# Hybrid decoder layer: another order of work in the last half of the mixers and behind it

### Which function is being tuned?

```python
h   = rms_norm(x, norm_mix)
q_a, k_a, v_a, q_r, f_r, i_r, g_r = split(h @ w_in)
att = rms_norm(sliding_window_sink_attention(rope(q_a), rope(k_a), v_a), att_out_gain)   # window 128
rec = rms_norm_per_head(hgrn2_chunkwise(q_r, f_r, i_r)) * hg_out_gain * silu(g_r)        # chunks of 64
x   = x + concat(att, rec) @ w_out
x   = x + CrossAttn(rms_norm(x), rms_norm(mem))      # 4 heads, 256 memory tokens
x   = x + (silu(gate) * up) @ w_down                 # gate, up from rms_norm(x)
y   = rms_norm(x, norm_final)
```

### Which lines change?

Four places of the order are changed; no instruction is added, removed or changed.

1. VectorE: in half 7 the eight norm chunks leave slots 4 to 8. They run in one piece behind the half, followed by the four `att_scale(6, ...)`, ahead of the additions of `wout(2, 4)` and `(2, 5)`. `att_scale(6)` no longer alternates with the updates of item 15, and `att_scale(7)` moves from behind the copies of `xb(1)` to directly behind the updates of item 15.
2. ScalarE, half 7: `hg_exp(14)` and `swa_exp(14, 1)` go ahead of the copy of slot 3; `att_root(6)` goes ahead of slot 5 and `swa_den(14)`.
3. TensorE, behind the half: `att_sum(7)` and `hg_U(15)` go ahead of `x_scores(0)`.
4. ScalarE, behind the half: `att_root(7)` goes ahead of `x_exp(0)`.

```diff
 (pe_program, behind the halves)
     hg("g", 15)
+    att_sum(7)
+    hg_U(15)
     x_scores(0)
-    hg_U(15)
     hg_O(14)
     xb(0)
     hg_O(15)
     xb(1)
-    att_sum(7)
     hg_SS(14)
 (act_program, half)
         swa_exp(n0, 0)
-        slot(hi, 3)
-        hg_exp(a)
-        swa_exp(n0, 1)
+        if hi < 7:
+            slot(hi, 3)
+            hg_exp(a)
+            swa_exp(n0, 1)
+        else:
+            hg_exp(a)
+            swa_exp(n0, 1)
+            slot(hi, 3)
         slot(hi, 4)
         hg_exp(b)
         swa_exp(n1, 0)
+        if hi == 7:
+            att_root(hi - 1)
         slot(hi, 5)
         swa_den(n0)
-        if hi > 0:
+        if 0 < hi < 7:
             att_root(hi - 1)
         swa_exp(n1, 1)
 (act_program, behind the halves)
     hg_silu("g", 15)
+    att_root(7)
     x_exp(0)
...
     xb_copy(1)
-    att_root(7)
     xb_copy(2)
 (dve_program, half: the same in slots 4, 5, 6 and 8)
-        if hi != 1:
+        if hi not in (1, 7):
             half_norm(hi, ALL[0:2])
 (dve_program, behind the halves)
+    half_norm(7, ALL)
+    for hh in range(4):
+        att_scale(6, hh)
     wout(2, 4)
     wout(2, 5)
...
     hg_am(15)
-    for k in range(4):
-        hg_rec(15, 2 * k, 2 * k + 2)
-        att_scale(6, k)
+    hg_rec(15, 0, 8)
+    for hh in range(4):
+        att_scale(7, hh)
     hg_og(14)
     xb_copy(0)
     hg_og(15)
     xb_copy(1)
-    for hh in range(4):
-        att_scale(7, hh)
     xb_copy(2)
```

### What does the profiler show before the change?

How to read it: one execution, slowest core, us unless ns; L and a number is a source line. 1 busy time by engine, 2 the same in 40 slices (tenths; PEclk the granted TensorE clock), 3 DMA queues, 4 the chain that set the end, 5 groups by cost and what they waited for, 6 DMA issues and landing times.

```text
span 993.1 us, 17269 instructions; the slowest of 8 cores (985.5 to 993.1 us)
## 1 busy us (share of the span) xinstructions
PE 940.0 (95%) x5270; PEld 456.9 (46%) x5270; DVE 480.4 (48%) x872; ACT 426.8 (43%) x767; POOL 153.3 (15%) x311
## 2 busy tenths in 40 slices
PE   3888999999999889999999999999999999999996
PEld 1444575455455334344444444444444444444444
DVE  4168678597666764356464121343221343211377
ACT  3488877877778556455553111000111000111343
POOL 4113343223313241000011000000000000000000
PEclk9889999999999999999999999999999999999998
DMA  7995398553461773200127232221222221000026
GB/s 154 174 212 136 60 139 233 104 86 109 102 107 34 137 137 58 43 1 1 21 38 128 49 44 43 32 36 29 43 43 32 42 38 29 1 1 1 1 110 230
DMA packets 41558, 74.88 MB, mean 75 GB/s; under 512 B 3968, under 2 KB 9856, under 8 KB 41344
## 3 DMA queue, kind: packets, MB, share of 16 engines
q0 software_dynamic: 25488, 45.82, 30.1%
q1 hardware_dynamic: 15984, 27.96, 8.7%
HBM read 109.48 MB, written 9.44 MB: 120 GB/s over the span
## 4 chain that ended last, share of the span: by engine, by line
PE 86%; DVE 5%; issue 3%; ACT 2%; DMA 1%; SPq 0%; DVEq 0%; ACTq 0%; POOL 0%; POOLq 0%
PE PS L923 30%; PE PS L502 15%; PE PS L448 12%; PE PS L806 6%; PE PS L592 5%; PE PS L893 4%; PE PS L461 3%; PE PS L424 2%; DVE H L1310 1%; PE PS L696 1%; DVE X L1707 1%; DMA X<-xT 1%; PE PS L714 1%; PE PS L535 1%; PE PS L722 1%
## 5 line engine op out<-in xcount | busy, mean ns | idle before, releaser
L923 PE MATMUL PS<-HTF,W 128*128 128x512 bf16 x1408 | 305.0, 379 | 0.7 <-DVE HTF L1310 0.7
L923 PEld LDWEIGHTS PS<-HTF,W 128*128 128x128 bf16 x1408 | 137.7, 98 | 167.3 <-issue 1.6
L1275 ACT ACTIVATE GS<-PS 128x512 f32<-128x512 f32 x88 | 52.5, 597 | 345.6 <-PE PS L923 345.6
L1728 POOL DMA_DIRECT2D W<-wu x174 | 93.0, 553 | 573.4 <-PE PS L923 188.2
L1680 DVE TENSOR_TENSOR HID<-PS,GS 128x512 bf16<-128x512 f32 x88 | 60.9, 692 | 232.8 <-PE PS L923 232.3
L448 PE MATMUL PS<-H,W 128*128 128x512 bf16 x576 | 141.3, 391 | 9.8 <-DVE H L1310 6.6
L1397 DVE TENSOR_TENSOR X<-PS,X 128x512 f32<-128x512 f32 x96 | 66.3, 691 | 95.4 <-PE PS L502 59.2
L502 PE MATMUL PS<-HID,W 128*128 128x512 bf16 x480 | 103.9, 379 | 0.0
L448 PEld LDWEIGHTS PS<-H,W 128*128 128x128 bf16 x576 | 54.5, 100 | 75.7 <-issue 23.6
L502 PEld LDWEIGHTS PS<-HID,W 128*128 128x128 bf16 x480 | 47.0, 98 | 56.6
L806 PE MATMUL PS<-H,W 128*128 128x512 bf16 x256 | 60.1, 386 | 2.6 <-DVE H L1310 2.6
(11 more groups left out here) (137 smaller groups left out, 1017.9 us busy)
## 6 DMA issues: line engine op xcount, KB each, us to landing
W<-wu POOLq DMA_DIRECT2D x158, 256.0 KB, 5.1
X<-xT SPq DMA_DIRECT2D x12, 1024.0 KB, 13.3
yT<-X SPq DMA_DIRECT2D x6, 1024.0 KB, 4.3
W<-wu POOLq DMA_DIRECT2D x16, 224.0 KB, 3.4
X<-xT SPq DMA_DIRECT2D x8, 256.0 KB, 8.4
yT<-X SPq DMA_DIRECT2D x8, 256.0 KB, 2.4
T<-pos SPq DMA_DIRECT2D x4, 256.0 KB, 6.8
MEMX<-memT SPq DMA_DIRECT2D x1, 1024.0 KB, 33.2
```

What stands on the lines that cost most here:

```text
L923: mm = pe.matmul(M.PS[pb][:, :], lhsT=w[:, c * 128:(c + 1) * 128], rhs=M.HTF[g][:, c, :], start=c == 0, stop=c == 7)
L1728: pool.dma_start(out=dst, in_=M.wu[unit_of(key), :, 0:n]).then_inc(*T["w%d" % s].tick())
```

### How long did it take before?

| | us |
|---|---|
| median of 3 runs | 994.01 |
| the profiled execution | 994.1 |
| its span, slowest core (core 5) | 993.1 |
| spans of the other cores | 985.5 to 992.1 |
| TensorE busy (core 5) | 940.0 |
| VectorE busy | 480.4 |
| ScalarE busy | 426.8 |
| GpSimd busy | 153.3 |

### What did the forecast say?

TensorE's stops were the bound, with VectorE overfull in half 7 and idle behind it; afterwards VectorE's queue bounds the stretch. Core 5's span 993.1 − 3.9 − 4.7 = 984.5, plus 1.2, plus 1.0 gives 986.7 us, range 984.0 to 991.0.

### Faster or slower?

Run time went down by 0.8%.

The changed kernel takes 986.32 us (median of 5 runs) against 993.84 us of the kernel before beside it; the ratio is 0.992, with a 95% interval of 0.9903 to 0.9937. The profiled execution took 986.46 us.

What follows compares the result with a forecast made beforehand.

Steps and rivals of the forecast that it cites:

- 3.9 us sooner: Half 7: TensorE goes on with item 14's projection g at 334.7 instead of 338.58.
- ScalarE's chain as the next bound: End of half 7: ScalarE's roots, denominators and copies are next to end TensorE's wait; last copy at 332.6.
- a stop of 0.8 us left: Ahead of item 14's projection g: TensorE still waits 0.8 us instead of 1.93.
- The chain of 21.6 us along VectorE's queue: Behind half 7: VectorE's instructions from 335.1 to the first cast of `xb(0)` sum to 21.6 us, ending at 356.7.
- TensorE's own work from the projection g to `xb(1)`: Behind half 7: TensorE alone needs 18.7 us from 334.7, until 353.4, leaving some 3 us in hand.
- 1.3 us in one term: From `xb(1)` to `x_scores(1)`: 1.3 us of slow clock is lost from the old 9.6 us; 6.4 remain.
- the slower rival: Rival D, behind half 7: the low clock stays and TensorE becomes the bound; 1005 us, chance 0.03.
- the 8.6 forecast: Behind half 7, core 5: `x_scores(1)` starts at 363.2 instead of 371.80, 8.6 us sooner.
- the allowance for the loads: Sum: 1.2 us added to core 5's span of 984.5 for the slowest of eight cores, giving 985.7.
- B: Rival, behind half 7: DMA becomes the bound, loads land when they did before; 990.4 us, chance 0.20.
- C: Rival: half 7 isn't shortened, another wait replaces the two removed; only 4.7 us behind it come; 989.4 us, chance 0.09.
- D: Rival, 334 to 357: granted clock falls to 0.50 and stays, `x_scores(1)` 11 us later; 1005 us, chance 0.03.

Runs made afterwards that it cites:

- g6: Changed kernel with seven norm chunks in VectorE's gaps of half 7 and the X group 3 load issued once xo 5 has landed; 986.93 us, ratio 0.9923.
- u1: Changed kernel with the eight norm chunks put back in slots 4, 5, 6 and 8 of half 7; 989.04 us, ratio 0.9944.
- u3: Changed kernel with the state products of item 15 put back behind `x_scores(0)`; 990.69 us, ratio 0.9961.
- v1: Changed kernel with the eight norm chunks behind half 7 cut to 256 of their 512 tokens; 986.58 us, ratio 0.9941.
- d2: Changed kernel with GpSimd issuing units xo 2, 3 and 4 ahead of the state scalings of item 14; 990.96 us, ratio 0.9975.

### Why the prediction came out as it did

The forecast was 986.7 us and the measurement 986.32, but not every step behind it held, and part of the closeness is luck: the same kernel took 989.01 when it was measured again.

**Half 7.** The prediction put item 14's projection g 3.9 us sooner, with ScalarE's chain as the next bound and a stop of 0.8 us left. Measured behind item 15's value projection it moved from 22.88 to 18.99: 3.89 us, with 0.60 left. The root and the exchange were worth 0.78 and 0.98 when undone alone.

**Behind the half.** Predicted were 356.8 for `xb(1)` and 363.2 for `x_scores(1)`; measured 356.37 and 363.04 on a core that had arrived 0.35 sooner. The chain of 21.6 us along VectorE's queue, made of durations of the kernel before, was right to 0.1 us, and its last cast is the releaser that the trace names.

The other side of that comparison was short. TensorE's own work from the projection g to `xb(1)` was put at 18.7 us. In g6, where VectorE's run is shorter, core 2 shows it nearly without a stop:

```profile
332.03 1.89 PE L448 MATMUL PS<-H,W 128*128 128x512 bf16 x8 [0.60 <-DVE X L1413]
...
351.79 2.00 PE L574 MATMUL PS<-W,XVT 128*128 128x512 bf16 x8 [0.19 <-DVE W L1335]
```

The two starts lie 19.8 us apart with 0.2 us of waiting, so the work is 19.6 us. On core 5 of the changed kernel they lie 22.0 us apart, and TensorE has 2.4 us in hand, not 3. This changed nothing in the forecast, as VectorE was still the bound.

**What failed: the clock in the sum.** The prediction counted the low clock with 1.3 us in one term, from core 5 alone, and otherwise gave it a price only in the slower rival. In truth the cores of the kernel before had spent 0 to 10.2 us of the interval at the low level, and six of eight cores of the changed kernel none. The shortest interval, on cores that never had the low clock, went from 52.9 (core 4) to 47.6, 5.3 us; the medians went from 55.0 to 48.3, 6.7 us. On core 5 it went from 56.1 to 47.7, 8.4 us, near the 8.6 forecast. The forecast held there because it followed core 5 from start to start, with the lost clock inside; but about 3 of the 8.4 us are what core 5 had lost against core 4 (56.1 for 52.9), which kept the high clock. That these are the clock's is an inference, supported by u1 and u3, where the clock fell again with the stops. The prediction also overlooked that its own core 5 had lost 1.5 us to the clock behind `x_scores(1)` (621.3 us to the end; 619.8 after), which is why core 5's span fell to 982.8 instead of 984.5. The Trainium skill (TensorE: Matmul & The Clock Gate, section What's actually happening) describes the low clock as the default that activity releases. The traces agree in kind: behind the stops of 1.49 and 1.68 us of u3 the granted clock was 0.50, and with the stops shortened no core of the changed kernel spent more than 3.4 us of its interval there.

**What failed: the allowance for the loads.** 1.2 us were added for the slowest core. Core 6 lost more: its interval was 51.5 us, 3.9 over the 47.6 of a core without waits, from waits of up to 2.46 us for xo units and 3.4 us at the low clock. It had come to the stretch 1.4 us ahead of core 5, so its span is 2.6 us longer (985.4 for 982.8), where 1.2 had been allowed. This error and that of 1.7 us in core 5's span had opposite signs, which is how the sum came out within half a microsecond: that is luck.

**The rivals.** B, the loads as the bound, was given 0.20 and wasn't what happened on most cores, but it was closer than that: in v1 2.1 us less of VectorE's work was already enough to show it on half of the cores. The Trainium skill (DMA: Bandwidth & Descriptors, section Issuing engines are not separate DMA queues) says that loads issued by SyncE and by GpSimd run on the same 16 DMA engines and interleave. d2 agrees with it, as XVT's 10.7 instead of 6.7 us show. The strict reading that made it a rival, by which an issue moved ahead gains nothing, did not come true in the changed kernel: issued at 345.5 on core 5 instead of 350.2, XVT landed at 352.0 instead of 356.1. C did not occur: in the half only small waits came in place of the removed ones, the longest for a unit of `xa`, 0.62 us on core 5 and 1.31 on core 3, whose projection g came 0.4 us later than that of the others. D needed the low clock for some 23 us; the most that any core had in its interval was 10.2, in the kernel before itself.

### What carries over to other kernels?

Follow the queue of the engine that lets the busiest one go, instruction by instruction with durations from the trace; a chain of some 40 instructions could be forecast to a tenth of a microsecond, whereas mean shares of busy time say nothing of it. Add to each stop of TensorE what the clock behind it costs, since here a stop of 1.5 to 2 us could cost as much again. And when an order is tightened, look at the DMA share of the stretch: here it stood at 1.03 afterwards, and from then on a still better order of the compute engines gained nothing in the time, until a load that wasn't urgent was moved out.

### What did the runs show of the hardware that I had not expected?

No stop of TensorE longer than 2 us was needed for the clock to fall. In u1 a stop of 1.93 us ahead of the projection g, with stops of 1.56 and 0.32 us in the ten microseconds before it, was followed by 2.73 to 3.57 us for its eight products on four of eight cores. On the other four, with nearly the same stop (1.77 to 1.93 us), these products took 1.89 us; three of them had had the low clock until some 5 us before, and one kept the high clock throughout. Cores of one execution of one program thus differ by 1.7 us in one projection.

Three 256 KB loads issued on GpSimd's queue delayed a 512 KB load of SyncE's queue by about 4 us on all eight cores (9.7 to 10.8 us to landing instead of 5.3 to 7.1), though the three had been issued 2 to 7 us ahead of it.
